# A residual copy cut into tiles on GpSimd's queue, and output weights loaded under the latent attention

**Profile.** How to read it: one execution, slowest core, us unless ns; L and a number is a source line. 1 busy time by engine, 2 the same in 40 slices (tenths; PEclk the granted TensorE clock), 3 DMA queues, 4 the chain that set the end, 5 groups by cost and what they waited for, 6 DMA issues and landing times. The chain is left out here.

```text
span 6507.1 us, 154864 instructions
## 1 busy us (share of the span) xinstructions
PE 5646.8 (87%) x66428; PEld 3472.0 (53%) x66428; DVE 3135.2 (48%) x7054; ACT 1854.2 (28%) x4224; POOL 804.4 (12%) x896
## 2 busy tenths in 40 slices
PE   5999995888896599997989999868889956999979
PEld 1444443888664355554434444458885633555544
DVE  0233333444564477775313333344446554777733
ACT  0111111333353244442111111123324422444411
POOL 0000001443230000000000000034323200000000
PEclk9999997999998799998999999979999977999989
DMA  7211112222211100002431111132212111000033
GB/s 249 97 48 52 48 49 83 83 82 76 75 54 35 42 15 13 12 13 84 145 135 51 48 56 52 45 102 76 80 54 82 49 37 33 11 13 14 11 137 118
DMA packets 336608, 416.23 MB, mean 64 GB/s; under 512 B 103638, under 2 KB 263638, under 8 KB 334926
## 3 DMA queue, kind: packets, MB, share of 16 engines
q1 hardware_dynamic: 317040, 332.27, 15.8%
q0 software_dynamic: 18864, 74.33, 3.5%
q10 hardware_dynamic: 48, 0.05, 0.0%
HBM read 263.23 MB, written 143.33 MB: 62 GB/s over the span
## 5 line engine op out<-in xcount | busy, mean ns | idle before, releaser
L585 PE MATMUL a_ps_p<-a_w,a_hT 128*128 128x512 f32 (+1 forms) x3808 | 1605.3, 582 | 0.6 <-DVE a_hT L439 0.6
L585 PEld LDWEIGHTS a_ps_p<-a_w,a_hT 128*128 128x128 f32 x3808 | 720.5, 190 | 847.7 <-issue 820.5
L2229 PE MATMUL t_ps_s<-l_kT_all,t_qT 96*32 96x288 f32 x12288 | 887.1, 414 | 15.2 <-DMA t_qT<-mla_q 15.2
L2171 DVE CUSTOM_DVE_ANT_0 t_raw<-t_ps_s,t_zero 128x576 f32<-128x576 f32 x768 | 566.3, 737 | 323.3 <-PE t_ps_s L2229 310.5
L2149 ACT ACTIVATE t_raw<-t_raw,t_top 128x576 f32<-128x576 f32 x768 | 586.0, 764 | 15.7
L2187 DVE STREAM_TRANSPOSE t_probsT<-t_raw 128x576 f32<-128x576 f32 x768 | 587.7, 766 | 0.1
L397 ACT ACTIVATE a_proj<-a_ps_p 128x512 f32<-128x512 f32 (+1 forms) x238 | 139.4, 586 | 1321.5 <-PE a_ps_p L585 1315.0
L2255 PE MATMUL t_ps_o<-t_probsT,l_v_all 128*64 128x128 f32 x6912 | 422.0, 276 | 77.8 <-DVE t_out L2197 77.8
L2527 PE MATMUL e_ps_y<-e_w,e_mT 128*128 128x512 f32 x1088 | 476.2, 596 | 13.8 <-DMA e_w<-w_out 13.8
L2229 PEld LDWEIGHTS t_ps_s<-l_kT_all,t_qT 96*32 96x32 f32 x12288 | 334.8, 110 | 286.2 <-issue 53.2
L2255 PEld LDWEIGHTS t_ps_o<-t_probsT,l_v_all 128*64 128x64 f32 x6912 | 379.4, 138 | 167.5 <-DVE t_probsT L2187 122.9
(11 more groups left out here) (296 smaller groups left out, 8416.7 us busy)
## 6 DMA issues: line engine op xcount, KB each, us to landing
s_feat<-conv_rwkv SPq DMA_DIRECT2D x68, 704.0 KB, 5.2
m_w<-w_mod SPq DMA_DIRECT2D x12, 2048.0 KB, 8.0
a_w<-w_in SPq DMA_DIRECT2D x12, 2048.0 KB, 18.7
conv_rwkv<-a_cv SPq DMA_DIRECT2D x34, 640.0 KB, 3.0
feat_attn<-a_fT SPq DMA_DIRECT2D x34, 576.0 KB, 3.5
a_x<-stream SPq DMA_DIRECT2D x34, 512.0 KB, 3.7
e_x<-stream POOLq DMA_DIRECT2D x34, 512.0 KB, 6.1
e_mix<-mix_tok SPq DMA_DIRECT2D x34, 512.0 KB, 5.5
```

The costliest lines, as they stand in the source:

```text
L585: mm = nc.tensor.matmul(ps_p[c % 4][:, 0:hi - lo], hT[:, k, :], w[:, k, lo:hi], start=(k == 0), stop=(k == KD - 1))
L2171: nc.vector.tensor_tensor_reduce(raw[:, u % N_RAW, j, :, :], ps_s[:, n % SLOTS, :, 0:HALF * W], zero[:, :, :], -1.0, 3.0e38, ALU.add, ALU. ...
L2229: mm = nc.tensor.matmul(ps_s[rows, n % SLOTS, a, 0:HALF * W], qT[:, t % 2, 2 * hp + e, j * W:(j + 1) * W], kT[:, a * HALF:(a + 1) * HALF, ...
```

**Starting point.**

| what | kernel before |
|---|---|
| time, median of 3 runs | 6496.98 us |
| the profiled execution's own time | 6508.53 us |
| its span in the profile | 6507.1 us |
| TensorE matmul busy | 5646.8 us (87%) |
| VectorE busy | 3135.2 us (48%) |
| ScalarE busy | 1854.2 us (28%) |
| GpSimd busy | 804.4 us (12%) |
| mean granted TensorE clock | 0.944 of full |
| bytes moved by transfers | 416.23 MB |

**Reference program.**

```python
def split_proj(x, cond, l, P):
    mod = jax.nn.silu(cond) @ P['w_mod'][l] + P['b_mod'][l]
    shift, scale, gate = jnp.split(mod, 3, -1)
    h = rms_norm(x, P['norm_w'][l]) * (1 + scale) + shift
    return jnp.split(h @ P['w_in'][l], SPLIT_POINTS, -1), gate
...
def latent_layer(x, c, s0, k_ctx, v_ctx, ckv_ctx, krope_ctx, l, P):
    ...
    o_m = blocked_attention(qm, jnp.concatenate([kc, km], 1), jnp.concatenate([vc, vm], 1), MLA_SCALE)
    o_m = o_m.reshape(B, T, D_MLA) * jax.nn.silu(g_m)
    return x + gate * (jnp.concatenate([o_r, o_n, o_m], -1) @ P['w_out'][l])
```

**Patch.** The modulation stage now copies only the first two tiles (256 rows) of the input to the stream. In the projection stage GpSimd's queue copies tiles 2 to 16, at most two ahead by the semaphores, and SyncE waits for a tile's copy before it loads that tile. The projection is in the loop over the layers, so these copies are made in both layers, from the input to the first block each time. The output weights get a tensor that lives from before the latent keys to the end of the output stage; SyncE loads its eight parts of 512 KB during the latent attention, one with each of the query tiles 2 to 9, and waits for them there. The output stage no longer loads them or waits for them.

```diff
--- before.py
+++ after.py
@@ -123,7 +123,7 @@
             def _(pool):
                 pool.memset(zero[:, :, :], 0.0).then_inc(zero_done, 1)
                 pool.dma_start(bm[0:2, :], d["b_mod"]).then_inc(bias_in, 16)
-                pool.dma_start(d["stream"][0:TOK, :], d["x"]).then_inc(misc_out, 16)
+                pool.dma_start(d["stream"][0:2 * P, :], d["x"][0:2 * P, :]).then_inc(misc_out, 16)
                 pool.wait_ge(zero_done, 1)
                 fr = d["feat_rwkv"].rearrange("(c p) n -> p c n", p=P)
                 with nc.allow_non_contiguous_dma(reason="single zero columns"):
@@ -277,6 +277,7 @@
         feat_out = [core.sem("a_feat0_out"), core.sem("a_feat1_out")]
         conv_out = [core.sem("a_conv0_out"), core.sem("a_conv1_out")]
         cache_out = core.sem("a_cache_out")
+        x_copied = [core.sem(f"a_x{p}_copied") for p in range(2)]
 
         groups = [range(0, 4), range(4, 6), range(6, 10), range(10, 14), range(14, 16)]
         ng = len(groups)
@@ -325,6 +326,7 @@
                         if t > 0:
 
                             sp.wait_ge(xn_done, t)
+                            sp.wait_ge(x_copied[(t + 1) % 2], 16 * ((t + 1) // 2))
                         sp.dma_start(x[:, (t + 1) % 2, :], d["stream"][bass.ds(stream_row + (t + 1) * P, P), :]).then_inc(x_in[(t + 1) % 2], 16)
                     if t > 2:
                         store_conv(t - 3)
@@ -349,6 +351,18 @@
                     sp.wait_ge(feat_out[p], n * each_feat)
                     sp.wait_ge(conv_out[p], n * each_conv)
                 sp.wait_ge(cache_out, 64)
+
+            @block.gpsimd
+            def _(pool):
+
+                for t in range(2, NT):
+                    if t > 3:
+
+                        pool.wait_ge(xn_done, t - 2)
+                        pool.wait_ge(x_copied[t % 2], 16 * (t // 2 - 1))
+                    pool.dma_start(d["stream"][t * P:(t + 1) * P, :], d["x"][t * P:(t + 1) * P, :]).then_inc(x_copied[t % 2], 16)
+                for p in range(2):
+                    pool.wait_ge(x_copied[p], 16 * ((NT - 1 - p) // 2))
 
             @block.scalar
             def _(act):
@@ -2046,7 +2060,7 @@
                 turns(over_key_tiles(pe, body))
 
 
-def phase_latent_attention(core, l, keys):
+def phase_latent_attention(core, l, keys, w_out):
 
 
     nc, d = core.nc, core.dram
@@ -2083,6 +2097,7 @@
         ps_s = mem.enter_context(nc.psum_tensor("t_ps_s", [P, SLOTS, 2, CHUNK], F32))
         ps_o = mem.enter_context(nc.psum_tensor("t_ps_o", [P, CHUNK], F32))
         ps_m = mem.enter_context(nc.psum_tensor("t_ps_m", [P, CHUNK], F32))
+        w_in = core.sem("t_w_in")
         ident_in, filled, fold_done = core.sem("t_ident_in"), core.sem("t_filled"), core.sem("t_fold_done")
         q_in = [core.sem(f"t_q{p}_in") for p in range(2)]
         out_sent = [core.sem(f"t_out{p}_sent") for p in range(2)]
@@ -2106,6 +2121,10 @@
                     row = CTX + t * P
                     sp.dma_start(qT[:, t % 2, :, :], d["mla_q"].rearrange("(h e) n -> e h n", e=MLA_D)[:, :, row:row + P])\
                         .then_inc(q_in[t % 2], 16)
+                    if 1 < t < 2 + KD:
+                        sp.dma_start(w_out[:, t - 2, :], d["w_out"][bass.ds(l, 1), (t - 2) * P:(t - 1) * P, :]
+                                     .rearrange("a p n -> (a p) n")).then_inc(w_in, 16)
+                sp.wait_ge(w_in, 16 * KD)
 
             @block.gpsimd
             def _(pool):
@@ -2372,14 +2391,13 @@
                                             ALU.mult).then_inc(out_done, 1)
 
 
-def phase_output(core, l):
+def phase_output(core, l, w):
 
 
     nc, d, hold = core.nc, core.dram, core.hold
     with ExitStack() as mem:
         def sb(name, shape):
             return mem.enter_context(nc.sbuf_tensor(name, shape, F32))
-        w = sb("e_w", [P, KD, D])
         gate_b = sb("e_gate", [P, 2, D])
         ident = sb("e_ident", [P, P])
         mix = sb("e_mix", [P, 2, D])
@@ -2390,7 +2408,7 @@
         y = sb("e_y", [P, 2, D])
         ps_t = [[mem.enter_context(nc.psum_tensor(f"e_ps_t{p}{i}", [P, 4, P], F32)) for i in range(2)] for p in range(2)]
         ps_y = [[mem.enter_context(nc.psum_tensor(f"e_ps_y{p}{i}", [P, CHUNK], F32)) for i in range(2)] for p in range(2)]
-        const_in, w_in = core.sem("e_const_in"), core.sem("e_w_in")
+        const_in = core.sem("e_const_in")
         mix_in = [core.sem(f"e_mix{p}_in") for p in range(2)]
         x_in = [core.sem(f"e_x{p}_in") for p in range(2)]
         y_out = [core.sem(f"e_y{p}_out") for p in range(2)]
@@ -2413,10 +2431,6 @@
                         hold(sp, "sp")
                     sp.dma_start(mix[:, tile.p, :], d["mix_tok"][bass.ds(tile.row, P), :]).then_inc(mix_in[tile.p], 16)
                     sp.dma_start(gates[:, tile.p, :], d["gate_tok"][bass.ds(tile.row, P), :]).then_inc(mix_in[tile.p], 16)
-                    if tile.t == 1:
-                        for k in range(KD):
-                            sp.dma_start(w[:, k, :], d["w_out"][bass.ds(l, 1), k * P:(k + 1) * P, :]
-                                         .rearrange("a p n -> (a p) n")).then_inc(w_in, 16)
                 over_tiles(sp, body)
 
             @block.gpsimd
@@ -2518,8 +2532,6 @@
                     if i == 0:
 
                         pe.wait_ge(mT_done, tile.n * 2 + 2)
-                        if tile.t == 0:
-                            pe.wait_ge(w_in, 16 * KD)
                         if tile.t > 1:
                             pe.wait_ge(y_done, tile.n - 1)
                         hold(pe, "pe")
@@ -2555,13 +2567,17 @@
                 phase_scans(core, l, local)
             with core.phase():
                 phase_neighbourhood(core, l, local)
-        with ExitStack() as mem:
-            keys = LatentKeys(core, mem)
-            for phase in (phase_latent_keys, phase_context_attention, phase_latent_attention):
+        with ExitStack() as mem_w:
+            w_out = mem_w.enter_context(nc.sbuf_tensor("e_w", [P, KD, D], F32))
+            with ExitStack() as mem:
+                keys = LatentKeys(core, mem)
+                for phase in (phase_latent_keys, phase_context_attention):
+                    with core.phase():
+                        phase(core, l, keys)
                 with core.phase():
-                    phase(core, l, keys)
-        with core.phase():
-            phase_output(core, l)
+                    phase_latent_attention(core, l, keys, w_out)
+            with core.phase():
+                phase_output(core, l, w_out)
 
 
 # ---- launch: one core ----
```

**Effect.** New time over old: 0.9945, so faster.

The changed kernel took 6465.91 us in the median (6453.36 to 6468.30, 4 runs), the kernel before 6498.58 us (6496.91 to 6502.26, 4 runs). The ratio is 0.9945 with a 95% interval of 0.9928 to 0.9962, so 25 to 47 us faster. The profiled executions differ by more than the medians, 6508.53 against 6466.24 us of their own time, and a table by stage shows why.

The account below looks back on a forecast made before the run. TensorE was taken as busy almost without gaps between the touched starts, with nothing removed there, so only waits at the starts shrink: head 23 + outputs 22 - projections 3 = 42 us, giving 6455 us, range 6442 to 6468.

Parts of the forecast that it names:

- the mechanism at the head of the program: Modulation start: the input copy delays the first weight slab; leaving 2 of 17 tiles there ends the stage some 23 us sooner.
- two other terms of the sum: Output stages start 11 us sooner each, 22 us in all; projections in both layers lose 3 us together.
- 27 + 16 = 43 us: Modulation start: 27 us of all sixteen engines for the copy plus two slabs at about 8.0 us each, TensorE's first wait.
- The term that failed in size: Output stage, each layer: without 4 MB of weights the first products begin near 6237 instead of 6247.95, 11 us sooner.
- Half of the step: Output stage: TensorE's 6.88 us of idling before the first products, ended by the weights, was to go.
- The other half: Output stage: without the weights crowding them, mix, gates and x of the first tiles land about 5 us earlier, at 6230.
- The third term: Projection start, each layer: 3 us of transfers for two early tiles may meet the first projection weights; 1 to 2 us charged.
- The forecast's way to the other side: Copies and weight loads hold up TensorE at every tile: 1.5 us for each of 32 loads, giving 6515 us; slower 0.02.

**Why the prediction was right, and which terms were off.**

The direction and the range held, and so did the mechanism at the head of the program; two other terms of the sum were off. A gain of 42 us was forecast, to 6455 us, in a range of 6442 to 6468. Measured were 6465.91 us, 32.7 us less between the medians and 31.0 us less in the stages that the change touches. That is 2 us from the edge of the range: both terms erred to the same side, and it is the width of the range that held the result. That the two profiled executions differ by 42.3 us, as forecast, is luck: 11.2 us of it are the second layer's scans, which the change does not touch.

The main cause of the gain is the head of the program: the first slab of modulation weights no longer lands together with an 8.9 MB copy. The forecast said that the copy and the first two slabs wait for the same transfer engines, 27 + 16 = 43 us, that 2 of 17 tiles leave 3 of 27 us, and that the stage ends 23 us sooner. Before, the transfer engines were busy for 90% or more of every 6 us from 6 to 42 us; after, from 6 to 18 us. In the changed kernel the first slab ended TensorE's wait at 18.3 instead of 42.7 us, and the stage ended 23.4 us sooner. From the first slab on, the stage kept its length, 94.9 against 93.9 us to the last row. With the copy alone changed, the kernel took 6483.91 us against 6499.42 us, a ratio of 0.9972 (0.9959 to 0.9984). That 43 us met the first slab's 42.7 us is partly luck, as the second slab landed only 44.8 us after its issue, some 47 us into the program; the difference is sound, for it landed 20.3 us after its issue in the changed kernel, 24.5 us sooner where 24 us were forecast.

The term that failed in size is the output stage: 11 us in each layer were forecast, 6.6 and 7.1 us came. Half of the step held: in the second layer TensorE had stood idle for 6.88 us before its first product, until the weights landed, and now stands idle for 0.86 us, until the last turned half is there. The other half failed: the forecast held that the 4 MB of weights crowd the first gates, and that without them the tanh of these gates, the first work of the stage, would start 5 us earlier, some 8 us after the stage's first load. It started 0.8 us earlier in the first layer and 1.3 us in the second: 11.9 us after the stage's first load instead of 12.7 and 13.2. The weights stood behind the gates in the queue. The estimate had taken mixed heads, gates and x of the first tiles for all that is left at that moment; it left out two broadcast loads of gate rows of 512 KB each, which stand ahead of them. With those put behind the loads of the first two tiles, the tanh started at 8.2 and 8.0 us and the output stages shrank by another 3.9 and 3.6 us, 10.5 and 10.7 us in all; in the second layer 1.1 us of it comes from issuing the gates sooner. With the weights alone moved, the two outputs lost 13.3 us, so the other part of the change did not take the rest away.

The third term was too small: 1 to 2 us in each projection were charged for copies that meet the first projection weights; the projections grew by 5.2 and 0.9 us. The copies did not meet the weights, they met the small loads in front of them. GpSimd's two early copies were issued at 117 us beside SyncE's loads of constants and landed after 7.7 us at most, while the first weights were issued only at 127.4 us. Four loads of modulation rows of 4 KB each took 7.1 instead of 2.9 us to issue in the first layer and 5.1 instead of 2.7 in the second, and the x load stood behind them in the queue. With the copies held until the first tile was normalised, and so issued beside the weight loads, the projections took 928.1 and 927.9 us, no more than before the change (928.8 and 930.1). Why the second layer lost only 0.9 us, though its first product came 2.4 us later, stays open.

The Trainium skill says in "DMA: Bandwidth & Descriptors", section "Issuing engines are not separate DMA queues", that transfers started by different engines run on the same 16 transfer engines and interleave. The traces agree at the head, where GpSimd's copy held SyncE's first slab until 42.7 us. In the projection GpSimd's two small copies made SyncE's four loads of modulation rows 4.2 us longer to issue; no run shows through what. The copy was on GpSimd's queue before and after, so what paid here was the other moment, not the other queue.

The forecast's way to the other side, copies and weight loads that hold up TensorE at every tile, did not happen: with the copies started later the projections kept their length while copying 15 tiles, and the latent attention took 749.2 us with and without the weight loads. Its price was loosely summed: 1.5 us for each of 32 loads is 48 us, which gives 6503 us; the 6515 us that it named would take 1.9 us for each.

What stays open is the wandering of the scans, 618.8 to 634.7 us over the six traces; no run isolated its cause.

**What to carry to other kernels.**

A large copy that nobody needs yet is not free on an otherwise idle queue while other loads are awaited: move it under a stage that waits for no transfers, and let its first part start only after that stage's own first loads. Before you price the removal of one load from a stage's start, list every load that is issued there: the next one in line becomes the wait, and here putting 1 MB of later-needed rows behind was worth more than half of what removing 4 MB was. When one stage wanders by 16 us from run to run, read changes of a few us from the length of the stages they act on.

**What was not expected of the hardware.**

Small loads were held up by a copy beside them: four loads of 4 KB, each scattered to single elements of 128 partitions, took 7.14 us to issue beside two 512 KB copies, and 2.67 us without them; a 64 KB load in the same stretch took 5.9 instead of 2.6 us to land. The issue itself took longer, so every load behind it in the queue was late too. And the scans, the same instructions each time, took 618.8 to 634.7 us in the twelve stretches of the six traces. The mean granted clock of TensorE goes along with it: three stretches at 0.95 of full took 618.8 to 623.1 us, two at 0.93 took 630.1 and 634.7 us, and the seven at 0.94 lie between 622.9 and 632.8 us. Whether the clock is the cause was not tried.
